# Order of the three passes of a split product: per k, or outermost within a unit and output block

## The chip, the core and the metric

The kernel runs on one core of a Trainium2 chip. The metric is the device time of one execution in microseconds (us), from runs on the chip. TensorE multiplies matrices into the accumulation memory PSUM; VectorE (DVE), ScalarE (ACT) and GpSimd (POOL) work elementwise; SyncE (SP) issues most transfers. A matmul of TensorE has a stationary operand of 128x128 (the weights, brought in by a load instruction of its own) and a moving operand, whose columns stream through.

## The reference, cut to what matters

One inference step of a decoder layer with width 2048, on 272 prompt tokens (16 of them meta tokens) and 64 sample tokens (8 sequences of 8):

```python
xn = rmsnorm(x, g_mix)
z = xn @ w_in + b_in                       # 2048 -> 11,272 columns: q, k, v, gates, o, u, c, b, ga, gb
h, m_state = mlstm_fn(q, k, v, ig, lf)     # 4 heads of 256, per head a 256x256 state
h_a = sigmoid(zo) * h
y_b = zb * conv(zc * zu)                   # width 3, 1024 channels
merged = sigmoid(zga) * (h_a @ p_a) + sigmoid(zgb) * (y_b @ p_b)
x = x + merged @ w_o
u = relu(rmsnorm(x, g_ffn) @ w_up)         # 2048 -> 8192
x = x + (u * u) @ w_down                   # 8192 -> 2048
y = rmsnorm(x, g_final)
```

All arrays are float32. The large products are the ones with w_in, p_a, p_b, w_o, w_up and w_down.

## The kernel before

Each large product is computed with features on PSUM's partitions: the weights are stationary, the activations (336 token columns, or 322 or 320 of them where fewer are needed) are the moving operand. To keep float32 accuracy each operand is split into a high and a low part, which TensorE takes in its faster format float32r: w is w_high + w_low, x is x_high + x_low. The product is then the sum of three: high by high, high weights by low activations, low weights by high activations. Rows of the profile name a matmul as out<-moving,stationary, so these three read `x_high,w_high`, `x_low,w_high` and `x_high,w_low`; in the down product the moving tensors are u_high and u_low, in the product with w_o merged_high and merged_low, with p_a h_a_high and h_a_low, with p_b y_b_high and y_b_low.

Work goes in **units**. A unit is a piece of weights of 512 by 256: four k tiles (UK = 4) of 128 rows and 256 columns, which are two output blocks b of 128. SyncE brings it into one of four slots of `raw` (RING = 4). ScalarE copies it to `w_high` (line 647), VectorE subtracts to get `w_low` (line 1005), and TensorE does 24 matmuls: two blocks by four k by three kinds. These are issued by `blocks`; its helper `product` (line 1543) is what the profile has as the line of all of them. The semaphores of the ring are `landed` (transfer done), `high_done`, `low_done` and `unit_used` (TensorE is through with the slot). `unit` waits for `low_done` once, ahead of its first matmul, and its last matmul increments `unit_used`, on which the splits of the same slot wait.

The units follow in a fixed order, written out by hand: convolution (322 columns, 32 units), four heads (24 units each, four of which are the state times q and not split-product units), eight merge groups (12 units each), the product with w_o (32 units), and four chunks of up and down products (64 units each). Four units accumulate one group of outputs (two in the products with p_a and p_b). `evacuated` tells TensorE that an accumulator is free.

The very first unit has code of its own, `first_unit`, since its inputs come in by halves. It goes through two k at a time; for each such half it runs all high by high matmuls of both output blocks (b0 k0, b0 k1, b1 k0, b1 k1), then four with x_low, then four with w_low. The change doesn't touch it. The last unit of the kernel calls `blocks` for one output block at a time.

Of the kernel before, what the change touches and what calls it, by code (L numbers as in the profile page):

```python
# [29 lines left out]
P = 128  # L30
# [7 lines left out]
UK = 4  # L38
# [5 lines left out]
def build(nc, x_prompt, x_sample, state_C, state_n, state_m, state_conv, meta, g_mix, w_in, b_in,  # L44
# [76 lines left out]
    with ExitStack() as ctx:  # L121
# [3 lines left out]
        def tile(stack, name, shape, dt=F32):  # L125
            return stack.enter_context(nc.sbuf_tensor(name, shape, dt))
# [3 lines left out]
        wh = tile(ctx, "w_high", [P, RING, UK, WPITCH], F32R)  # L130
        wl = tile(ctx, "w_low", [P, RING, UK, WPITCH], F32R)
# [1409 lines left out]
        def _(pe):  # L1541
            def product(out, lhsT, rhs, start=True, stop=True):
                return pe.matmul(out, lhsT, rhs, start=start, stop=stop)  # L1543
# [56 lines left out]
            def blocks(s, acc, rh, rl, kb, c0, first, last, ks=range(UK), bs=range(GB)):  # L1600

                w, n = s % RING, acc.shape[2]
                for b in bs:
                    for k in ks:
                        hi, lo = (t[:, w, k, P * b:P * b + P] for t in (wh, wl))
                        mh, ml = (t[:, kb + k, c0:c0 + n] for t in (rh, rl))
                        product(acc[:, b, :], hi, mh, start=first and k == 0, stop=False)
                        product(acc[:, b, :], hi, ml, start=False, stop=False)
                        ins = product(acc[:, b, :], lo, mh, start=False, stop=last and k == UK - 1)
                return ins  # L1610

            def unit(base, s, acc, rh, rl, kb, c0, first, last):

                pe.wait_ge(low_done, RING + base + s + 1)
                blocks(s, acc, rh, rl, kb, c0, first, last).then_inc(unit_used, 1)
# [86 lines left out]
            with pe.Fori(0, H) as h:  # L1702
                for p in range(UH):
                    g, u, base = ORDER[p], PART[p], U_HEAD + UH * h
                    if g == G_C:
# [5 lines left out]
                        for k in range(NB // 2):  # L1711
                            b = NB // 2 * (u // GB) + k
                            q = qm[:, u % GB, P * b:P * b + P]
                            product(M[2][:, 0:DV], q, wh[:, p % RING, k, 0:GC], start=u == 0 and k == 0, stop=False)
                            ins = product(M[2][:, 0:DV], q, wl[:, p % RING, k, 0:GC], start=False, stop=u == 3 and k == 3)
                        ins.then_inc(unit_used, 1)
                    else:
                        n, c0 = (T, 0) if g in (1, 2) else (TO, T0)
# [14 lines left out]
                    if p == 9:  # L1733
# [5 lines left out]
                        for n, ((k0, nk), (q0, nq, off)) in enumerate(zip(KT, QT)):  # L1739
                            out = M[2][0:nk, off:off + nq] if n < 2 else M[3][0:nk, off - QT[2][2]:off - QT[2][2] + nq]  # L1740
                            for d in range(GB):
                                ins = product(out, kT[:, d, k0:k0 + nk], qT[:, d, q0:q0 + nq], d == 0, d == GB - 1)
                        ins.then_inc(s_sc, 1)
                    if p == 13:
# [3 lines left out]
                        for d in range(GB):  # L1748
                            ins = pe.transpose(M[3][0:NR, P * d:P * d + P], kT[:, d, 2 * P:T], ident[:])  # L1749
                        ins.then_inc(s_vtr, 1)  # L1750

                    if p == 18:
# [5 lines left out]
                        for e in range(GB):  # L1758
# [7 lines left out]
                            for n in (1, 2):  # L1766
                                (k0, nk), (q0, nq, off) = KT[n], QT[n]
                                pe.matmul(out[:, q0 - T0:q0 - T0 + nq], vt[0:nk, n - 1, c], E[0:nk, off:off + nq],  # L1768
                                          start=False, stop=False, skip_group_check=True)
                            pe.matmul(out[:, TP - T0:TO], cq[:, c], fold[:], start=False, stop=True,  # L1770
                                      skip_group_check=True)
                        for n in range(2):
                            ins = product(M[3][:, 0:TO], onesr[:], ksum[:, n, :], n == 0, n == 1)
# [4 lines left out]
                        for d in range(GB):  # L1778
# [8 lines left out]
                            ins = product(out, kwm[:, KR, c], vst[:, 0, :], False, True)  # L1787
                        ins.then_inc(s_cpp, 1)
                    if 19 <= p < 23:

                        i = p - 19
# [4 lines left out]
                        for b in (2 * i, 2 * i + 1):  # L1796
                            pe.wait_ge(s_kwm, (NB + 1) * h + b + 2)
                            for d in range(GB):
                                ins = product(M[b % 2][:, DV * d:DV * d + DV], kwm[:, b % KR, P * d:P * d + P],
                                              vst[:, in_stack[b][0], 0:DV])  # L1800
                            ins.then_inc(s_cup, 1)
                    if p == 23:
                        pe.wait_ge(s_const, NCONST)
                        pe.wait_ge(s_cst, 1 + 8 * h + 7)
                        for n in range(2):
                            ins = product(M[0][0:NB, 0:DK], nsel[:, n, :], kst[:, n, :], n == 0, n == 1)
# [78 lines left out]
            def last_group():  # L1885

                c, jj = NCH - 1, NMG // 2 - 1
                for pair in range(2):
                    pe.wait_ge(evacuated, G_FF + 2 * NMG * c + NMG + 2 * jj + pair + 1)
                    for u in range(NU - pair):  # L1890
                        pe.wait_ge(s_ul, 1 + NMG * c + 2 * u + 2)
                        unit(U_FF + UCH * c + 4 * NMG + 8 * jj, 4 * pair + u, ACC[pair][:, :, 0:TO], uh, ul,
                             UK * u, 0, u == 0, u == NU - 1)
                pe.wait_ge(s_ul, 1 + NMG * c + 2 * NU)
                pe.wait_ge(low_done, RING + U_FF + UCH * c + 4 * NMG + 8 * jj + 8)
                for b in range(GB):
                    blocks(7, ACC[1][:, :, 0:TO], uh, ul, UK * (NU - 1), 0, False, True,
                           bs=(b,)).then_inc(s_lastb, 1)
# [25 lines left out]
            for n, nt in enumerate((P, P, TS)):  # L1924
                ins = pe.matmul(M[0][0:nt, n:n + 1], tmp[:, 1, P * n:P * n + nt], ones[:, 0:1], start=False,
                                stop=n == 2, skip_group_check=True)
# [30 lines left out]
```

## Time and profile before

| | |
|---|---|
| median of 2 runs | 1841.51 us (1840.86 to 1842.17) |
| profiled execution, its own time | 1840.89 us |
| its span, first to last instruction | 1839.1 us |
| TensorE matmuls, weight loads | 12,561 each, busy 99% |
| VectorE, ScalarE, GpSimd busy | 52%, 39%, 2% |
| moved | 292.86 MB, 159 GB/s on average |

The profile is of one execution. PE is TensorE's matmuls, PEld its weight loads, which overlap with them. Matmuls are pipelined: the duration of one is its passage and overlaps with the next one's, so the price of one in a stream is the distance from its start to the start of the next. Starts in the timeline are rounded to 0.01 us.

### The profile page before, as it was taken

The numbers are of one execution on the slowest core, as the hardware profiler recorded it, in microseconds if no ns is written. First come the engines' busy times: TensorE is split into PE (matmuls) and PEld (weight loads), VectorE is DVE, ScalarE is ACT, GpSimd is POOL, SyncE is SP. The second block draws the span as 40 slices with busy tenths as digits, with TensorE's granted clock in tenths as the row PEclk, the third lists the DMA queues.
The fourth block names the chain that finished last, engine by engine and source line by source line (L and its number), as shares of the span: only waits on it lengthen the run. The fifth ranks groups of instructions, "written<-read, shape, count | busy, mean of one in ns | idle before, by whom it ended". The sixth has DMA issues, their size and how long they took to land.

```text
span 1839.1 us, 33621 instructions
## 1 busy us (share of the span) xinstructions
PE 1829.6 (99%) x12561; PEld 1826.2 (99%) x12561; DVE 948.6 (52%) x1078; ACT 708.3 (39%) x863; POOL 40.9 (2%) x87
## 2 busy tenths in 40 slices
PE   9999999999999999999999999999999999999998
PEld 9999999999999999999999999999999999999998
DVE  6665656565644444445565544454445544455543
ACT  6444454544433333333433333333223333233433
POOL 2001000000100000000000000000000000000000
PEclk9999999999999999999999999999999999999999
DMA  8455767685654554544454444445444544444442
GB/s 230 149 137 184 191 193 218 191 228 174 188 152 143 154 150 147 149 156 151 137 156 154 149 148 150 151 144 160 149 148 139 158 150 152 148 154 150 137 158 94
DMA packets 293653, 292.86 MB, mean 159 GB/s; under 512 B 10743, under 2 KB 291223, under 8 KB 293609
## 3 DMA queue, kind: packets, MB, share of 16 engines
q1 hardware_dynamic: 282260, 282.12, 50.6%
q10 hardware_dynamic: 11044, 9.81, 1.6%
q8 instruction: 29, 0.48, 0.1%
q0 software_dynamic: 304, 0.34, 0.1%
q14 instruction: 16, 0.12, 0.0%
HBM read 280.05 MB, written 12.17 MB: 159 GB/s over the span
## 4 chain that ended last, share of the span: by engine, by line
PE 99%; DMA 0%; SPq 0%; ACT 0%; issue 0%
PE ps L1543 98%; PE ps L1881 0%; PE ps L1565 0%; PE ps L1699 0%; PE ps L1698 0%; PE ps L1768 0%; DMA x_tok<-in_meta_tokens_dram 0%; PE ps L1770 0%; SPq L416 0%; PE ps L1761 0%; PE ps L1764 0%; PE ps L1762 0%; PE ps L1816 0%; PE ps L1749 0%; SPq L415 0%; PE ps L1920 0%
## 5 line engine op out<-in xcount | busy, mean ns | idle before, releaser
L1005 DVE TENSOR_TENSOR w_low<-raw,w_high 128x1024 fp32r<-128x1024 f32 x511 | 619.0, 1224 | 587.5 <-ACT w_high L647 584.3
L647 ACT ACTIVATE w_high<-raw 128x1024 fp32r<-128x1024 f32 x511 | 533.2, 1056 | 668.8 <-PE ps L1543 662.4
L1543 PE MATMUL ps<-x_low,w_high 128*128 128x320 f32 (+2 forms) x2432 | 753.2, 310 | 0.0
L1543 PE MATMUL ps<-x_high,w_high 128*128 128x320 f32 (+2 forms) x2432 | 752.3, 310 | 0.1
L1543 PE MATMUL ps<-x_high,w_low 128*128 128x320 f32 (+2 forms) x2432 | 750.9, 309 | 0.0
L1543 PEld LDWEIGHTS ps<-x_high,w_high 128*128 128x128 f32 x2432 | 458.2, 189 | 0.7 <-issue 0.3
L1543 PEld LDWEIGHTS ps<-x_low,w_high 128*128 128x128 f32 x2432 | 458.0, 188 | 0.1
L1543 PEld LDWEIGHTS ps<-x_high,w_low 128*128 128x128 f32 x2432 | 456.1, 188 | 0.0
L1543 PE MATMUL ps<-u_high,w_low 128*128 128x320 f32 x1024 | 316.0, 309 | 0.0
L1543 PE MATMUL ps<-u_high,w_high 128*128 128x320 f32 x1024 | 315.7, 308 | 0.0
L1543 PE MATMUL ps<-u_low,w_high 128*128 128x320 f32 x1024 | 314.6, 307 | 0.0
L1543 PEld LDWEIGHTS ps<-u_low,w_high 128*128 128x128 f32 x1024 | 192.4, 188 | 0.0
L1543 PEld LDWEIGHTS ps<-u_high,w_low 128*128 128x128 f32 x1024 | 192.4, 188 | 0.0
L1543 PEld LDWEIGHTS ps<-u_high,w_high 128*128 128x128 f32 x1024 | 192.2, 188 | 0.0
L1543 PE MATMUL ps<-merged_high,w_low 128*128 128x320 f32 x256 | 79.0, 309 | 0.0
L1543 PE MATMUL ps<-merged_high,w_high 128*128 128x320 f32 x256 | 78.9, 308 | 0.0
L1543 PE MATMUL ps<-merged_low,w_high 128*128 128x320 f32 x256 | 78.7, 307 | 0.0
L937 ACT ACTIVATE u_high<-u_squared 128x640 f32 (+1 forms) x32 | 23.7, 740 | 140.0 <-DVE u_squared L1469 140.0
L1543 PEld LDWEIGHTS ps<-merged_low,w_high 128*128 128x128 f32 x256 | 48.1, 188 | 0.0
L1543 PEld LDWEIGHTS ps<-merged_high,w_low 128*128 128x128 f32 x256 | 48.1, 188 | 0.0
L1543 PEld LDWEIGHTS ps<-merged_high,w_high 128*128 128x128 f32 x256 | 48.0, 188 | 0.0
L1464 DVE SCALAR_TENSOR_TENSOR u_relu<-ps,r_bc 128x640 f32<-128x640 f32 x32 | 26.4, 824 | 40.1 <-PE ps L1543 40.1
(317 smaller groups left out, 1151.7 us busy)
## 6 DMA issues: line engine op xcount, KB each, us to landing
raw<-in_w_in_dram SPq DMA_DIRECT2D x175, 512.0 KB, 3.8
raw<-in_w_up_dram SPq DMA_DIRECT2D x128, 512.0 KB, 3.8
raw<-in_w_down_dram SPq DMA_DIRECT2D x128, 512.0 KB, 3.4
raw<-in_w_o_dram SPq DMA_DIRECT2D x32, 512.0 KB, 3.6
C_state<-in_state_mlstm_C_dram SPq DMA_DIRECT2D x16, 512.0 KB, 6.9
raw<-in_state_mlstm_C_dram SPq DMA_DIRECT2D x16, 512.0 KB, 4.2
out_dram<-C_state ACTq DMA_DIRECT2D x8, 1024.0 KB, 8.0
raw<-in_p_a_dram SPq DMA_DIRECT2D x16, 512.0 KB, 4.5
```

Source lines behind the costliest of these rows:

```text
L647: a.activation(wh[:, s % RING, :, 0:GC], raw[:, s % RING], ACT.Copy).then_inc(high_done, 1)
L937: a.activation(uh[:, ds(GB * j, GB), 0:TO], uq[:], ACT.Copy).then_inc(s_uh, 1)
L1005: v.tensor_tensor(wl[:, s % RING, :, 0:GC], raw[:, s % RING], wh[:, s % RING, :, 0:GC].bitcast(F32), ALU.subtract).then_inc(low_done, 1)
L1464: v.scalar_tensor_tensor(ur[:], ACC[pair][:, :, 0:TO], 0.0, scale_u, ALU.max, ALU.mult) \
L1543: return pe.matmul(out, lhsT, rhs, start=start, stop=stop)
```

## The change

In `blocks`, the loop over k stood outside and the three kinds of product inside. Now the three kinds (passes) stand outside and k inside: for an output block, four matmuls high by high with k = 0 to 3, then four high weights by low activations, then four low weights by high activations. The start flag is on the first matmul of a group as before, the stop flag on the last.

```diff
                 w, n = s % RING, acc.shape[2]
                 for b in bs:
-                    for k in ks:
-                        hi, lo = (t[:, w, k, P * b:P * b + P] for t in (wh, wl))
-                        mh, ml = (t[:, kb + k, c0:c0 + n] for t in (rh, rl))
-                        product(acc[:, b, :], hi, mh, start=first and k == 0, stop=False)
-                        product(acc[:, b, :], hi, ml, start=False, stop=False)
-                        ins = product(acc[:, b, :], lo, mh, start=False, stop=last and k == UK - 1)
+                    for i, (wt, mt) in enumerate(((wh, rh), (wh, rl), (wl, rh))):
+                        for k in ks:
+                            ins = product(acc[:, b, :], wt[:, w, k, P * b:P * b + P], mt[:, kb + k, c0:c0 + n],
+                                          start=first and i == 0 and k == 0, stop=last and i == 2 and k == UK - 1)
                 return ins
```

TensorE's order in a unit of the last down products, before: the row with the waits opens the unit, and the three kinds alternate.

```order
L1543 MATMUL ps<-u_high,w_high 128x320 [waits low_done,u_low_ready]
L1543 MATMUL ps<-u_low,w_high 128x320
L1543 MATMUL ps<-u_high,w_low 128x320
L1543 MATMUL ps<-u_high,w_high 128x320
L1543 MATMUL ps<-u_low,w_high 128x320
```

The same place after the change; "x4" is four matmuls in a row that differ in k alone.

```order
L1543 MATMUL ps<-u_high,w_high 128x320 [waits low_done,u_low_ready]
L1543 MATMUL ps<-u_high,w_high 128x320 x3
L1543 MATMUL ps<-u_low,w_high 128x320 x4
L1543 MATMUL ps<-u_high,w_low 128x320 x4
L1543 MATMUL ps<-u_high,w_high 128x320 x4
```

What moved: the matmuls of a kind now stand together, with the waits still on the first matmul of the unit; the fifth row is the second output block.

TensorE's order at the program's start, `first_unit`, which is the same before and after: its second half (k = 2 and 3), with both output blocks in each group.

```order
L1543 MATMUL ps<-x_high,w_high 128x322 [waits high_done,x_high_ready]
L1543 MATMUL ps<-x_high,w_high 128x322 x3
L1543 MATMUL ps<-x_low,w_high 128x322 [waits x_low_ready]
L1543 MATMUL ps<-x_low,w_high 128x322 x3
L1543 MATMUL ps<-x_high,w_low 128x322 [waits low_done]
L1543 MATMUL ps<-x_high,w_low 128x322 x3
```

Nothing moved here; the place shows that one unit of the kernel before already has its passes outermost. On VectorE, ScalarE and SyncE the orders of the two kernels are the same.

## Rows read from the trace of the kernel before

**Rows 1.** The page: span, busy time, the clock in 40 slices, the chain's shares

```profile
span 1839.1 us, 33621 instructions
PE 1829.6 (99%) x12561; PEld 1826.2 (99%) x12561; DVE 948.6 (52%) x1078; ACT 708.3 (39%) x863; POOL 40.9 (2%) x87
...
PEclk9999999999999999999999999999999999999999
...
PE 99%; DMA 0%; SPq 0%; ACT 0%; issue 0%
PE ps L1543 98%; PE ps L1881 0%; PE ps L1565 0%; PE ps L1699 0%; PE ps L1698 0%; PE ps L1768 0%; DMA x_tok<-in_meta_tokens_dram 0%; PE ps L1770 0%; SPq L416 0%; PE ps L1761 0%; PE ps L1764 0%; PE ps L1762 0%; PE ps L1816 0%; PE ps L1749 0%; SPq L415 0%; PE ps L1920 0%
```

**Rows 2.** All of TensorE's waits: us in total, times, longest

```profile
PE ps L1551 <- POOL ident L541: 1.6, 1, 1.6
PE ps L1553 <- DMA vec_rows<-in_g_mix_dram: 0.3, 1, 0.3
PE ps L1565 <- DMA x_tok<-in_meta_tokens_dram: 0.2, 1, 0.2
```

**Rows 3.** The page's groups: busy us, mean ns of one, idle before and its releaser

```profile
L647 ACT ACTIVATE w_high<-raw 128x1024 fp32r<-128x1024 f32 x511 | 533.2, 1056 | 668.8 <-PE ps L1543 662.4
...
L1543 PE MATMUL ps<-x_high,w_low 128*128 128x320 f32 (+2 forms) x2432 | 750.9, 309 | 0.0
...
L1543 PE MATMUL ps<-u_high,w_low 128*128 128x320 f32 x1024 | 316.0, 309 | 0.0
...
L1543 PE MATMUL ps<-merged_high,w_low 128*128 128x320 f32 x256 | 79.0, 309 | 0.0
```

**Rows 4.** Two stretches of up and down products: busy us (instructions) per engine, clock, DMA

```profile
1200.00:1400.00 200.00, 200.00 (x1372) 200.00 (x1371) 91.13 (x84) 63.54 (x63) 0.00 (x0) 1.00 0.48 152
1400.00:1600.00 200.00, 200.00 (x1372) 200.00 (x1371) 92.30 (x85) 64.09 (x64) 0.00 (x0) 1.00 0.47 150
```

**Rows 5.** TensorE's timeline in a down product: start, duration, instruction

```profile
1501.18 0.31 PE L1543 MATMUL ps<-u_high,w_high 128*128 128x320 f32 x1
1501.32 0.31 PE L1543 MATMUL ps<-u_low,w_high 128*128 128x320 f32 x1
1501.47 0.31 PE L1543 MATMUL ps<-u_high,w_low 128*128 128x320 f32 x1
1501.62 0.31 PE L1543 MATMUL ps<-u_high,w_high 128*128 128x320 f32 x1
1501.76 0.31 PE L1543 MATMUL ps<-u_low,w_high 128*128 128x320 f32 x1
...
1502.93 0.31 PE L1543 MATMUL ps<-u_high,w_high 128*128 128x320 f32 x1
```

**Rows 6.** TensorE's timeline in the second half of `first_unit`, and what follows it

```profile
11.61 0.76 PE L1543 MATMUL ps<-x_high,w_high 128*128 128x322 f32 x4
12.21 0.76 PE L1543 MATMUL ps<-x_low,w_high 128*128 128x322 f32 x4
12.80 0.76 PE L1543 MATMUL ps<-x_high,w_low 128*128 128x322 f32 x4
13.40 0.38 PE L1565 MATMUL ps<-ident,x_tok 128*128 128x128 f32 x2
```

**Rows 7.** TensorE's timeline in the second unit: third and last of 24 matmuls

```profile
14.92 0.31 PE L1543 MATMUL ps<-x_high,w_low 128*128 128x322 f32 x1
...
18.01 0.31 PE L1543 MATMUL ps<-x_high,w_low 128*128 128x322 f32 x1
```

**Rows 8.** TensorE's timeline at a head's state update, and the matmul behind it

```profile
203.99 0.64 PE L1543 MATMUL ps<-v_stack,kw_masked 120*128 120x256 f32 x4
204.46 0.31 PE L1543 MATMUL ps<-x_high,w_high 128*128 128x320 f32 x1
```

## The prediction

> **What bounds the kernel now.** I read the page's summary first, because it decides what kind of question this is. TensorE is at work for 1829.6 of 1839.1 us, its clock row stands at the upper level (2.4 GHz) from end to end, and the chain that ended last is 99% TensorE, 98% of it the one helper line 1543 [rows 1]. The list of TensorE's waits comes next: 1.6, 0.3 and 0.2 us, all three in the first microseconds, and nothing after [rows 2]. So no semaphore, transfer or other engine sets the time after the start. VectorE's splits and ScalarE's splits are fed in a ring, and ScalarE stands idle 668.8 us in front of its splits, released by TensorE: the weights are ready long before they are wanted [rows 3]. What is left is one number: the distance between the starts of two matmuls. (The 310 ns that the groups give as the mean of one matmul is its whole passage; passages overlap, so it isn't the price of one.) The table by stretches gives the price: 1372 matmuls in 200 us, in each of two stretches, so 200/1372 = 145.8 ns for one of 320 columns [rows 4]. The timeline of a block of the down product agrees: from 1501.18 to 1502.93 us are twelve steps in 1.75 us, 145.8 ns [rows 5]. At 2.4 GHz 320 columns are 133.3 ns, so each step carries 12.5 ns that are not columns.
>
> How many matmuls does the change touch? Of the kind low by high the groups have 2432 with x_low, 1024 with u_low, 256 with merged_low [rows 3], and the program has 128 each with h_a_low and y_b_low (eight merge steps, two units each, eight matmuls of each kind in a unit). Sum 3968; eight of them belong to the first unit of all, which has code of its own. So 3960 triples, 11,880 of the 12,561 matmuls [rows 1], and 11,880 x 145.8 ns = 1732 us of the span. One ns per step is 11.9 us, or 0.65%. A verdict beyond 2% (37 us, about what a measurement of this kernel can tell from no change) needs 3.1 ns per step.
>
> **The change part by part.** It removes nothing and adds nothing. Each block still has twelve matmuls of the same widths on the same accumulator, each with its own weight load: the page counts 12,561 loads for 12,561 matmuls [rows 1]. VectorE, ScalarE and SyncE keep their instructions in their order. The wait on low_done stays ahead of the unit, though the low weights are now first needed by the ninth matmul; since TensorE never waits there [rows 2] an unused freedom costs nothing, and the unit is still released by its last matmul, so the ring, the transfers and the evacuations keep their times. The start flag stays on the first matmul of a group and the stop flag on the last. Price of all this: 0 us.
>
> What moves is who follows whom. Before, of three steps one keeps the weights (high by high, then high by low, same k), one changes weights and moving tile (to low by high), and one goes on to the next k. Afterwards all steps inside a pass go to another k, with new weights and another row of the same moving tensor. The question is therefore whether the 12.5 ns of a step depend on its neighbour. The rows bear on it from three sides.
>
> (a) The step that stays. In the old order the step from u_low by w_high to u_high by w_low, from there to the next k, and the one between the two highs can be read apart in the block of [rows 5]. They all read 0.14 or 0.15 us. In particular the step 1501.47 to 1501.62, to the next k with fresh weights, which is of the kind that the new order is made of, is no dearer at this resolution than the step 1501.18 to 1501.32, which keeps its weights. By this the change is worth 0 ns per step, with a resolution of a few ns on one step, and less than one on the sum of a block.
>
> (b) The nearest row for the new order itself: the first unit of the kernel is already written pass by pass (two k instead of four, both output blocks inside a pass). With the clock up it runs three groups of four matmuls with 322 columns at 11.61, 12.21 and 12.80 us, and the next work starts at 13.40: twelve steps in 1.79 us, 149.2 ns [rows 6]. The next unit has the old order at the same width, the same tensors and with the transfers as busy: 21 steps from 14.92 to 18.01 us, 3.09 us, 147.1 ns [rows 7]. The difference is 2.1 ns. Over 11,880 steps that is +25 us. Its last group alone, 12.80 to 13.40, is 150 ns per step, +2.9 ns, +34 us. Against reading this as the price of the order stands that it is one dozen steps, the rounding of the starts (10 ns on 1.79 us is 0.8 ns a step), and that this unit goes back and forth between two output blocks after every second matmul, which the changed code does after twelve.
>
> (c) The state updates of the heads: four matmuls with 256 columns, each with fresh weights and the same moving tensor, from 203.99 to 204.46 us, 117.5 ns each [rows 8]. At 2.4 GHz 256 columns are 106.7 ns, so here a step carries 10.8 ns, 1.7 less than the 12.5 above. If fresh weights and one moving tensor were what makes that, the change would give 1.7 x 11,880 = 20 us back. The rounding of 0.47 us by 0.01 is 2.5 ns a step, so this is a bound and not a finding.
>
> So the neighbour's price lies between -1.7 and +2.9 ns, which is -20 to +34 us. I take 0: (a) is the only view with the same width, tensors and block as the work that is changed, and it holds the very kind of step that becomes common; (b) and (c) differ from the new order in something each. The sum against the profiled execution: 1840.9 us before (span 1839.1 and 1.8 around it), plus 0, is 1840.9; the median of the runs is 1841.5, 0.6 above the profiled one. I forecast 1842 us.
>
> A rule of the Trainium skill speaks against the change. The page TensorE: Matmul & The Clock Gate, Step-by-step, says that loading weights is an instruction apart so that one load can serve many matmuls, since weights mostly stay put. By it the old order, where high by low follows high by high on the same weights, is the one that could be made cheaper, and the new one gives this up. Here the trace has one load per matmul, so nothing of it is being used. The same section says that weights and the moving tile come in through two read ports and do not take bandwidth from each other; by that the order has no price, and the sum is the one above. By its formula for the gap (section Back-to-back issue gap: columns over the clock, and 2.5 ns) a step of 320 columns would be 135.8 ns; the trace has 145.8 and the measurement decides, but the page doesn't say where 10 ns come from, and that is why I don't call (b) impossible.
>
> **The rivals.** *Slower: the repeated weights, or the alternating moving tiles, were worth something.* Place: each step of line 1543's blocks. Price: that of the first unit, 2.1 ns a step, 1841.5 + 25 = 1866 us, and up to 1876 by its last group. Speaks for it: the only place in the trace with passes outermost runs 1.4% slower than its neighbour with all else alike. Against it: (a). It decides for "slower" by the bound from 3.1 ns a step, just over its dearest group. That is the case on the other side.
>
> *Faster: fresh weights with one moving tensor cost less.* Place: the same steps. Price: 1.7 ns a step, 1841.5 - 20 = 1821 us at most, half of that more likely (1831). Speaks for it: [rows 8]. Against it: the rounding, another width and other row counts in the state updates.
>
> *The change does not do what it says,* because loads or matmuls are put into another order or merged when the program is built. The built order shows groups of four where there were single rows, the same number in all, so I give this nothing of its own. A wait taking the place of another can't arise: no wait moved, and [rows 2] has nothing to uncover.
>
> **How the numbers follow.** No change (within 0.4%, 1835 to 1849): 0.57. The slower rival (1849 to 1878): 0.27, most of it near 1866. The faster one (1805 to 1835): 0.11. The remaining 0.05 lies beyond 2%, on either side, nearly all slower. The likeliest time is 1842. The range goes from 1829 to 1870: it holds the first case whole, some 0.2 of the slower one and 0.07 of the faster, 0.84 in all. Its lower end is the middle of the faster rival, its upper end is over the price of the first unit. Beyond 2%: faster 0.01, slower 0.05; a part of the slower rival's upper end (1876 against 1878) adds 0.01 to that. Within 2%: 0.93.
>
> **What the profile of the changed kernel would show.** The count of matmuls and loads stays 12,561. If I am right, a stretch of 200 us in the down products again has 1372 matmuls, within 3, and a block of twelve takes 1.75 us; TensorE's waits stay at three, at the start. If the slower rival is right, the same stretch has 1353 (200 us by 147.9 ns) and each group of four of the timeline takes 0.59 to 0.60 us in place of 0.58. If the faster one is right, it has up to 1388. The idle time of ScalarE ahead of its splits would only follow: shorter or longer with the unit of 24 matmuls, never TensorE's wait. The forecast would be wrong if steps of one kind, say between two rows of one tensor, turned out dearer than they are when other steps stand between them, which (a) can't exclude: there no two of them stand in a row. A second way is a clock below the upper level in some stretch, which would show in the clock row; nothing in the change makes TensorE idle, so I count it in the last 0.05.

## The result and the profile after

| | before | after |
|---|---|---|
| median | 1841.51 us (2 runs, 1840.86 to 1842.17) | 1820.34 us (2 runs, 1820.04 to 1820.64) |
| span of the profiled execution | 1839.1 us | 1818.3 us |
| after / before | | 0.9885, 95% interval 0.9843 to 0.9928 |

The change makes the kernel faster by 1.15%, or 21.2 us; the forecast was 1842 us with a range from 1829 to 1870, and the time lies under it. The gain is under 2%, but clear of no change.

The page of the kernel after answers [rows 1] line by line:

```profile
span 1818.3 us, 33621 instructions
PE 1808.8 (99%) x12561; PEld 1805.1 (99%) x12561; DVE 948.4 (52%) x1078; ACT 707.7 (39%) x863; POOL 40.9 (2%) x87
...
PEclk9999999999999999999999999999999999999999
...
PE 99%; DMA 0%; SPq 0%; ACT 0%; issue 0%
```

As many matmuls, as many weight loads, the same clock, the same bound. TensorE's busy time fell by 20.8 us, which is the whole difference of the spans. Its waits (against [rows 2]):

```profile
PE ps L1551 <- POOL ident L541: 1.6, 1, 1.6
PE ps L1565 <- DMA x_tok<-in_meta_tokens_dram: 0.2, 1, 0.2
```

Of the three waits at the start the one of 0.3 us is not there, and no new one came, so the waits don't account for the gain. The table by stretches (busy us and instructions of PE, PEld, DVE, ACT, POOL; clock; DMA share; GB/s), the last two rows against [rows 4]:

```profile
820.00:920.00 100.00, 100.00 (x708) 100.00 (x707) 54.40 (x59) 40.91 (x52) 0.00 (x0) 1.00 0.50 156
1200.00:1400.00 200.00, 200.00 (x1392) 200.00 (x1391) 93.09 (x85) 64.18 (x65) 0.00 (x0) 1.00 0.48 152
1400.00:1600.00 200.00, 200.00 (x1392) 200.00 (x1391) 93.21 (x87) 64.68 (x65) 0.00 (x0) 1.00 0.48 152
```

1392 matmuls where there were 1372: the price of a step itself fell. The first row is the product with w_o, whose moving tensor is merged: 708 in 100 us, about 141 ns (a count of a stretch is good to one or two). The longer rows mix up products (moving x) and down products (moving u). The timeline shows that these two went different ways. First a down product, one row per group of four, against [rows 5]:

```profile
1500.90 0.73 PE L1543 MATMUL ps<-u_high,w_high 128*128 128x320 f32 x4
1501.47 0.73 PE L1543 MATMUL ps<-u_low,w_high 128*128 128x320 f32 x4
1502.03 0.73 PE L1543 MATMUL ps<-u_high,w_low 128*128 128x320 f32 x4
1502.60 0.73 PE L1543 MATMUL ps<-u_high,w_high 128*128 128x320 f32 x4
```

A block of twelve takes 1.70 us (1500.90 to 1502.60) in place of 1.75, 141.7 ns a step. Now a product from x, at the same width of 320 columns, in a merge group:

```profile
599.89 0.74 PE L1543 MATMUL ps<-x_high,w_high 128*128 128x320 f32 x4
600.48 0.75 PE L1543 MATMUL ps<-x_low,w_high 128*128 128x320 f32 x4
601.06 0.75 PE L1543 MATMUL ps<-x_high,w_low 128*128 128x320 f32 x4
601.65 0.75 PE L1543 MATMUL ps<-x_high,w_high 128*128 128x320 f32 x4
```

Here twelve take 1.76 us, 146.7 ns a step. Before, products of this kind took 146.2 (the table below), so they became dearer. One kind of instruction, one width, one order, and two prices.

For the whole kernel I took, from the starts in the trace (whole ns), the distance from the first matmul of a unit to the first of the next. The means in ns for 24 matmuls, without the first unit of all, which the change doesn't touch:

| units | before | after | together |
|---|---|---|---|
| 128 with moving u, 320 columns | 3502 | 3401 | -12.9 us |
| 32 with merged | 3501 | 3400 | -3.2 us |
| 32 with h_a and y_b | 3503 | 3406 | -3.1 us |
| 32 with x, 336 columns | 3729 | 3581 | -4.7 us |
| 240 with x, 320 columns | 3510 | 3522 | +2.9 us |
| 31 with x, 322 columns | 3559 | 3583 | +0.8 us |

The sum is -20.3 us of the span's -20.8. The first unit of all was 0.5 us shorter in this execution (4315 ns against 4781), with the same code. The question for the experiments: why is the step cheap with u, merged, h_a, y_b and the 336-column slices of x, and dear with its 320-column slices?

### The profile page after: what moved, and what is told of

Its sections match the earlier page's. It is cut to its first block, busy times and chain, and to the rows that moved or that the text cites. A ratio compares the mean times of both kernels' runs of the same rounds, so it can differ in the third digit from the quotient of the medians.

```text
span 1818.3 us, 33621 instructions
## 1 busy us (share of the span) xinstructions
PE 1808.8 (99%) x12561; PEld 1805.1 (99%) x12561; DVE 948.4 (52%) x1078; ACT 707.7 (39%) x863; POOL 40.9 (2%) x87
## 4 chain that ended last, share of the span: by engine, by line
PE 99%; DMA 0%; SPq 0%; ACT 0%; issue 0%
PE ps L1543 98%; PE ps L1879 0%; PE ps L1565 0%; PE ps L1696 0%; PE ps L1697 0%; PE ps L1766 0%; DMA x_tok<-in_meta_tokens_dram 0%; PE ps L1768 0%; SPq L416 0%; PE ps L1759 0%; PE ps L1762 0%; PE ps L1760 0%; PE ps L1814 0%; PE ps L1747 0%; SPq L415 0%; PE ps L1918 0%
## 5 line engine op out<-in xcount | busy, mean ns | idle before, releaser
L1543 PE MATMUL ps<-x_high,w_high 128*128 128x320 f32 (+2 forms) x2432 | 458.0, 310 | 0.0
L1543 PE MATMUL ps<-x_low,w_high 128*128 128x320 f32 (+2 forms) x2432 | 456.4, 309 | 0.0
L1543 PE MATMUL ps<-x_high,w_low 128*128 128x320 f32 (+2 forms) x2432 | 456.2, 309 | 0.0
L1543 PEld LDWEIGHTS ps<-x_low,w_high 128*128 128x128 f32 x2432 | 382.0, 188 | 0.0
L1543 PEld LDWEIGHTS ps<-x_high,w_low 128*128 128x128 f32 x2432 | 381.9, 188 | 0.0
L1543 PEld LDWEIGHTS ps<-x_high,w_high 128*128 128x128 f32 x2432 | 380.7, 188 | 0.8 <-issue 0.3
L1543 PE MATMUL ps<-u_high,w_high 128*128 128x320 f32 x1024 | 186.7, 304 | 0.0
L1543 PE MATMUL ps<-u_low,w_high 128*128 128x320 f32 x1024 | 186.6, 304 | 0.0
L1543 PE MATMUL ps<-u_high,w_low 128*128 128x320 f32 x1024 | 186.6, 304 | 0.0
L1543 PEld LDWEIGHTS ps<-u_high,w_low 128*128 128x128 f32 x1024 | 156.8, 188 | 0.0
```

## The experiments

The place of the operands is the first suspect, since the instructions for u and for x differ in nothing else. No row of a profile shows addresses; the built program does. In it all of w_high, w_low, x_high, x_low, merged, h_a, y_b and u (high and low) start 128 bytes past a multiple of 256. Rows of weights of successive k are 1088 bytes apart and rows of moving tensors 1344; both are 64 more than a multiple of 256. The slices of u start at a row's beginning, so does the 336-column one of x; the 320-column slice of x starts 64 bytes into the row. I call the distance of moving k to weights k, modulo 256 bytes, o: 0 for u, merged, h_a, y_b and the 336-column slice, 64 for the 320-column slice of x, 56 for the 322-column one.

Theory A is that place, B that a repeated load of the same weights costs, C that going back and forth between high and low moving tensor costs. Times of runs with computation are medians next to runs of the kernel before on the same chip (1840.6 to 1840.8 us). The changed kernel was not run again there; by its ratio of 0.9885 it would take 1819.5 us (an estimate), where its own two runs have 1820.3. "Step" is the mean distance of starts in the trace, behind the first steps of a stretch, which can still be uneven. Code of the runs without computation is given in short form. Diffs are against the changed kernel if nothing else is said. Runs are named by the number of their section.

### 1. Repeated addresses, only the distance varied

```python
for d in list(range(0, 136, 8)) + [160, 192, 224, 256, 384, 512]:    # floats
    matmul(ps[2], big[:, 0:128], big[:, 1024:1088])        # 64 columns, a mark
    48 x matmul(ps[bank], big[:, 0:128], big[:, 2048 + d : 2048 + d + 320])
```

> This kernel leaves the whole computation out. It measures the disputed step by itself: 23 stretches of 48 matmuls with 320 columns, each with a weight load of its own, no semaphore and no other engine. Within a stretch every matmul has the same weights and the same moving columns; what differs from stretch to stretch is the distance between their addresses, 8192 bytes plus 0 to 512 bytes in steps of 32, then 640, 768, 896, 1024, 1536 and 2048. In all stretches the same weights are loaded again and again. Theory A (the place of the weights being loaded against the moving columns being read, modulo a small number of bytes, sets the price of a step): the stretches differ, between about 141.7 ns a step (the best units of the changed kernel) and 147 to 150 ns, with a period in the distance. Theory B (a repeated load of the same weights costs extra): all 23 stretches give one and the same step, about as dear as before the change or dearer, 146 ns or more. Theory C (going back and forth between the high and the low moving tensor costs extra): all 23 give one step near 141.7 ns.

All 23 stretches have the same step, 146.7 ns, 352 cycles of 2.4 GHz for 320 columns. The table by stretches, 6.6 us in each of three (d = 0, 16 floats, 384 floats):

```profile
25.50:32.10 6.60, 6.60 (x47) 6.60 (x46) 0.00 (x0) 0.00 (x0) 1.00 0.01 2
39.80:46.40 6.60, 6.60 (x47) 6.60 (x46) 0.00 (x0) 0.00 (x0) 1.00 0.00 0
182.90:189.50 6.60, 6.60 (x47) 6.60 (x46) 0.00 (x0) 0.00 (x0) 1.00 0.00 0
```

Theory A as I had put it, price by distance alone, has fallen, and so has C, which expected 141.7 ns. B expects just this picture. The run also shows that a step of 146.7 ns needs no other engine and no transfer.

### 2. The old order without repeated weights

```diff
-                    for i, (wt, mt) in enumerate(((wh, rh), (wh, rl), (wl, rh))):
-                        for k in ks:
...
+                    seq = [(k, wt, mt) for k in ks for wt, mt in ((wh, rh), (wl, rh), (wh, rl))]
+                    for j, (k, wt, mt) in enumerate(seq):
...
```

> Per k as before the change, but in the order high by high, low weights by high, high weights by low: no step keeps the weights of the one before it. Theory A: the loads read at the same distances from the moving columns as before the change (two of three at the distance of the same k, one at that of the next k), so 1841 us, and 145.8 ns a step in the down products. Theory B (the repeated load costs): as the changed kernel, 1820 us, 141.7 ns in the down products. Theory C (changing between moving tensors costs): two changes of moving tensor in three steps, as before, so 1841 us too.

1840.66 us, ratio to before 0.9999 (0.9988 to 1.001). The mean unit times are those of before to 1 ns (3502 with u, 3510 with x at 320 columns).

```profile
1200.00:1400.00 200.00, 200.00 (x1372) 200.00 (x1371) 90.84 (x84) 63.59 (x63) 0.00 (x0) 1.00 0.48 152
```

Theory B is out: without any repeat the time is the same.

### 3. Two passes

```diff
-                    for i, (wt, mt) in enumerate(((wh, rh), (wh, rl), (wl, rh))):
-                        for k in ks:
...
+                    seq = [(k, wh, mt) for k in ks for mt in (rh, rl)] + [(k, wl, rh) for k in ks]
+                    for j, (k, wt, mt) in enumerate(seq):
...
```

> Two passes in place of three: per k high by high and high weights by low, then all four low by high. One step in three still keeps its weights, as before the change. Theory A: in the down products one load in three reads at the distance of the same k in place of two in three, so about half of the gain there, 143.5 to 144 ns a step, and 1828 to 1836 us. Theory B: no gain, 1841 us. Theory C: moving tensors change in about two of three steps, so a third of the gain at most, 1834 to 1841 us.

1828.57 us, ratio 0.9934 (0.9912 to 0.9957); units with u 3440 ns, 143.3 a step. A unit now has eight steps that stay at the same k and 16 that go to the next, and 8 x 146.7 + 16 x 141.7 is 3440, as if each kind of step had a price of its own. The single steps say otherwise. In the trace the pass with two kinds takes 143.3 ns for a step that stays and 145.0 ns for one that goes on; only the pass of one kind behind it has 141.7. The old order refutes the sum too: 16 x 146.7 + 8 x 141.7 would be 3480, and its units have 3502. So the time is a mixture again, and a step's price depends on the steps around it.

### 4. k backwards

```diff
-                    for i, (wt, mt) in enumerate(((wh, rh), (wh, rl), (wl, rh))):
-                        for k in ks:
...
+                    seq = [(k, wt, mt) for wt, mt in ((wh, rh), (wh, rl), (wl, rh)) for k in reversed(ks)]
+                    for j, (k, wt, mt) in enumerate(seq):
...
```

> Passes outermost as in the changed kernel, but k goes from 3 down to 0 in each. Theory A: each load now reads at the distance of k-1 and not of k+1 against the moving columns, 128 bytes further in the cycle, so the step in the down products leaves 141.7 ns and goes to 144 ns or more, and that of the 320-column products from x changes too, in either direction; time anywhere but 1820, I say 1830 to 1865 us. Theories B and C: nothing changes against the changed kernel, 1820 us, 141.7 ns.

1844.0 us, ratio 1.0018 (1.0007 to 1.0029). Units with u take 3480 ns, those of 320 columns from x 3544 (medians; 145.0 and 147.7 ns a step). This is the decisive case of the first four: passes are outermost, weights never repeat, tensors alternate as rarely as in the changed kernel, and the gain is gone. The passes alone don't help; it matters which way they go through k.

### 5. Walking addresses, alone on TensorE

```python
w(k), m(k) = 1088 * k, 24576 + 1344 * k + o        # bytes; k = 0..3 in a circle, 48 matmuls of 320 columns
# forward with 8 offsets o; backwards with 2; only m walking; only w walking; the old order with 8 offsets
```

> Computation left out, matmuls of 320 columns alone, 32 stretches of 48. Now the addresses walk as in the kernel: weights of k at 1088 k bytes, moving rows at 1344 k bytes, plus an offset o. Stretches 1 to 8: k forward (one pass of the changed kernel) with o = 0, 32, ... 224 bytes; 9, 10: k backwards with o = 0 and 64; 11 to 19: weights fixed, moving rows in steps of 1344, 32, 64, 96, 128, 192, 256, 384, 512 bytes; 20 to 24: moving fixed, weights in steps of 1088, 32, 64, 128, 256 bytes; 25 to 32: the order of the kernel before with the eight offsets. Theory A (it is the place of the weights being loaded against the moving rows that stand before and after it, with k walking): stretch 1 gives 141.7 ns as the down products of the changed kernel, stretch 3 (o = 64) 146.7 as its products from x, stretch 9 gives 145.0, stretches with only one operand walking lie in between or at 146.7, stretch 25 gives 145.8. Theory D (what helps is only that the moving rows advance by other than the same address, whatever the weights do): stretches 1 to 8 are all alike, and 11 is 141.7 too. Theory E (it depended on the other engines or the transfers): all 32 alike.

| stretch | step, ns | in the kernels |
|---|---|---|
| forward, o = 0 | 141.7 | u after: 141.7 |
| forward, o = 64 | 146.7 | 320 columns of x after: 146.7 |
| forward, o = 32, 96 | 145.0, 145.0 | |
| forward, o = 128, 160, 192, 224 | 146.7, 148.3, 143.9, 147.0 | |
| backwards, o = 0; 64 | 145.0; 147.7 | run 4: 145.0; 147.7 |
| old order, o = 0; 64 | 145.8; 146.1 | before: u 145.9; x 146.2 |
| old order, other o | 146.1 to 147.9 | |
| moving rows walk by 1344 or 64, weights fixed | 145.0 | |
| moving rows walk by 128, 256, 384, 512 | 146.7 | |
| moving rows walk by 32, 96; by 192 | 147.2; 147.5 | |
| weights walk by 1088, 32, 64 or 256, moving fixed | 146.7 | |
| weights walk by 128 | 150.0 | |

The rows of the table by stretches for forward o = 0, forward o = 64 and forward o = 160, 6.6 us each; 48, 47 and 47 matmuls have a part in them. A count is good to one, so it can't resolve these differences; the table above is from the starts:

```profile
24.20:30.80 6.60, 6.60 (x48) 6.60 (x47) 0.00 (x0) 0.00 (x0) 1.00 0.01 2
38.20:44.80 6.60, 6.60 (x47) 6.60 (x47) 0.00 (x0) 0.00 (x0) 1.00 0.00 0
59.70:66.30 6.60, 6.60 (x47) 6.60 (x46) 0.00 (x0) 0.00 (x0) 1.00 0.01 2
```

Every price that the kernels have at 320 columns comes back, within 0.3 ns, with nothing but matmuls on the core and constants in the tiles. D (only the advance of the moving rows) and E (other engines) are out: with the same advance o decides between 141.7 and 148.3. Theory A stands in its second form: the price hangs on both addresses and on how they go from one step to the next. It did not foresee everything: walks of one operand alone were to lie at 146.7 or under it, and four of them are over it, up to 150.0. Of all 32 stretches only forward with o = 0 reaches 141.7, and the old order reaches 145.8 at best among its eight offsets: so at these the change was needed for the gain, but places decide what it brings. (The old order with moved tiles was not run in the kernel itself.)

### 6. Weights' pitch of 1024 bytes, in both kernels

```diff
-WPITCH = GC + 16
+WPITCH = GC
```

> The changed kernel with the rows of w_high and w_low 1024 bytes apart in place of 1088. Theory A: the weights of successive k then all have one place modulo 256 bytes while the moving rows still walk by 64, so the constant distance is gone; the down products leave 141.7 ns and the whole goes to 1835 to 1880 us. Theories B and C: 1820 us.

1836.35 us, ratio 0.9977 (0.9967 to 0.9987): within what A expected. Units with u take 3500 ns on average, half of them 3480 and half 3520; the 320-column ones from x fell from 3522 to 3503. Four fifths of the whole gain are gone when the 16 floats of padding between rows of weights are left out.

> The kernel before with the same pitch of 1024 bytes. Theory A: the price per step moves away from 145.8 ns in the down products, most likely up, 1845 to 1890 us. Theories B and C: 1841 us.

1842.80 us, ratio 1.0012 (1.0001 to 1.0022). Here A's direction was right and its size was not (1845 to 1890 us): units with u went from 3502 to 3507 only. That the old order mixes so many pairs of places that another pitch changes little would fit, but no run shows it.

### 7. The changed kernel with u, merged, h_a and y_b moved by 64 bytes

```diff
         sqacc = tile(ctx, "sq_acc", [P, GB, TO])
+        tile(ctx, "shift_rest", [P, 16])
```

Everything that is allocated behind this line moves, these four tensors with it; the units' own steps show what their move did.

> The changed kernel with everything that is allocated behind sq_acc moved on by 64 bytes (one pad of 16 floats): the moving tensors of the down product, of w_o and of the merge (u, merged, h_a, y_b) then stand to the weights, modulo 256 bytes, as the 320-column slices of x do. No instruction is changed. Theory A: these 192 units fall back from 3400 to 3520 ns, the step from 141.7 to 146.7, so +23 us: 1840 to 1846 us, all of the change's gain lost without touching its order. Theories B and C: no change against the changed kernel, 1820 us.

1843.61 us, ratio 1.0016 (1.0007 to 1.0026). All 191 units that could be read have 3520 ns, the number that the 320-column slices of x had all along.

```profile
820.00:920.00 100.00, 100.00 (x684) 100.00 (x684) 52.71 (x57) 39.95 (x50) 0.00 (x0) 1.00 0.47 148
1200.00:1400.00 200.00, 200.00 (x1366) 200.00 (x1365) 90.48 (x83) 63.56 (x63) 0.00 (x0) 1.00 0.47 149
```

684 in the product with w_o where the changed kernel has 708. No instruction differs, one pad does, and the change's whole gain is gone. This is the cause in the kernel itself, with the size foreseen (+23 us; measured +23.3 against 1820.3, or +24 against the estimate for this chip).

### 8. x moved so that its 320-column slices have o = 0

```diff
+        tile(ctx, "shift_x", [P, 48])
         xh = tile(ctx, "x_high", [P, KB, T], F32R)
         xl = tile(ctx, "x_low", [P, KB, T], F32R)
+        tile(ctx, "shift_back", [P, 16])
```

> The changed kernel, with x_high and x_low 192 bytes further on (a pad of 48 floats ahead of them and one of 16 behind, so that all later tiles lie as they did, modulo 256 bytes). The 320-column slices of x, which start 64 bytes into a row, then stand to the weights (modulo 256 bytes) as those of the down product do. Theory A: the 240 units of 320 columns from x fall from 3521 to 3400 ns, 29 us; the 322- and 336-column products (64 units) move by up to 6 ns a step, up to 9 us either way; so 1783 to 1801 us. Theories B and C (repeats, alternation of tensors): no change against the changed kernel, 1820 us.

1817.28 us, ratio 0.9873 (0.9857 to 0.989): a miss by 16 us. Up to the end of the merge, the 320-column units from x did fall, nearly all to between 3400 and 3456 ns. But from the third unit of the up products on they had 3480 (the third itself 3721), and so had those with u, whose place had not changed. The timeline shows where it began, at the one float32 product of the second normalization:

```profile
914.69 0.73 PE L1545 MATMUL ps<-x_high,w_high 128*128 128x320 f32 x4
915.25 0.73 PE L1545 MATMUL ps<-x_low,w_high 128*128 128x320 f32 x4
915.82 0.73 PE L1545 MATMUL ps<-x_high,w_low 128*128 128x320 f32 x4
916.39 0.70 PE L1545 MATMUL ps<-sq_acc,ones 128*128 128x320 f32 x2
916.68 0.98 PE L1545 MATMUL ps<-x_high,w_high 128*128 128x320 f32 x4
917.50 0.74 PE L1545 MATMUL ps<-x_low,w_high 128*128 128x320 f32 x4
918.08 0.74 PE L1545 MATMUL ps<-x_high,w_low 128*128 128x320 f32 x4
918.66 0.74 PE L1545 MATMUL ps<-x_high,w_high 128*128 128x320 f32 x4
```

Ahead of it a group of four takes 0.565 us, behind it 0.58, and it stayed so for 900 us. The same addresses have two steady states. They also bear on the period: the slices of x now lie 256 bytes further from the weights' rows than o = 0 would put them, and act like o = 0.

### 9. How a stretch is entered, and other widths

> Computation left out, matmuls alone, 37 stretches of 48. The run with x shifted had units of 3400 and units of 3480 ns at the very same addresses, so the state in which a stretch is entered may stay on. Stretches 1 to 13: one pass order of k forward, 320 columns, o = 0, entered behind one matmul of 16, 32, ... 288 columns; 14, 15: entered behind one float32 matmul of 64 and 320 columns. If the entry decides, some of these run at 141.7 and some at 145.0 ns; if not, all at 141.7. Stretches 16 to 31: 336, 322, 256 and 512 columns, each at o = 0, 56, 192, 248 bytes: by theory A the width keeps its extra over the column time where the offset is the same, 8.3 ns at o = 0 and 12 to 15 elsewhere. Stretches 32 to 35: 320 columns at o = 16, 32, 48, 240 bytes. Stretch 36: the order of the first unit (two k, two blocks) at 322 columns and o = 56; theory A says 150 ns as in the trace of the kernel before, and 37: the old order at the same place, 147.2.

Forward with o = 0 and 320 columns, by the one matmul in front: behind 16, 64, 80, 96, 112, 128, 160, 192, 224 and 256 columns the step settles at 141.7 ns, behind 32, 48 and 288 columns at 145.0 (142 and 148 in turn). Behind a float32 matmul of 64 columns it is 141.7, behind one of 320 columns 145.0. So the entry decides, though each entry was run once here (64 columns twice, with run 5). Two rows of the table by stretches, 6.4 us each behind 32 and behind 64 columns, show 46 and 48 matmuls (1.0 more is what the two steps give; a count is good to one):

```profile
32.20:38.60 6.40, 6.40 (x46) 6.40 (x45) 0.00 (x0) 0.00 (x0) 1.00 0.00 0
46.30:52.70 6.40, 6.40 (x48) 6.40 (x47) 0.00 (x0) 0.00 (x0) 1.00 0.00 0
```

Widths: over the pure column time, 336 columns at o = 0 carry 8.3 ns, as 320 do; 322 carry 14.3, 256 carry 11.7 and 512 carry 17.2. So my expectation that the extra at o = 0 is the same for all widths failed for three of four. At 320 columns o = 48 also gives 141.7; o = 16, 32 and 240 give 148.3, 145.0 and 147.0. The order of the first unit at its own width and offset gives 150.0 ns, the old order at the same place 147.2, and passes over four k, as in the changed kernel, 148.3.

### 10. One short matmul to change the state

To the kernel with x moved, behind the float32 product:

```diff
                 product(M[0][:, 0:TO], ones[:], sqacc[:, 0, :]).then_inc(s_r2p, 1)
+                pe.matmul(M[1][:, 0:192], xh[:, 0, 0:P], xh[:, 0, 0:192], start=True, stop=True)
```

> The changed kernel with x shifted (as in the run before last but one) and one more matmul, of 192 columns into a free bank, directly behind the float32 product of the second normalization in the first up product. In the shifted run everything before that float32 product ran at 3400 ns a unit and everything behind it (255 units) at 3480; alone on TensorE a float32 matmul of 320 columns left the slow state behind and one of 192 columns the fast one. If the state at entry is the cause, the 255 units go to 3400 ns and 20 us go with them: 1795 to 1799 us. If the slow units come from something in the up and down products themselves (evacuations, ScalarE's and VectorE's splits of u), one short matmul changes nothing: 1817 us.

1796.46 us, ratio 0.9757 (0.9741 to 0.9774). The same place of the timeline:

```profile
916.95 0.73 PE L1545 MATMUL ps<-x_high,w_low 128*128 128x320 f32 x4
917.52 0.70 PE L1545 MATMUL ps<-sq_acc,ones 128*128 128x320 f32 x2
917.81 0.49 PE L1868 MATMUL ps<-x_high 128*128 128x192 f32 x1
918.14 0.76 PE L1545 MATMUL ps<-x_high,w_high 128*128 128x320 f32 x4
918.74 0.73 PE L1545 MATMUL ps<-x_low,w_high 128*128 128x320 f32 x4
919.30 0.73 PE L1545 MATMUL ps<-x_high,w_low 128*128 128x320 f32 x4
```

And of the table by stretches, first for the run with x moved and then for this one:

```profile
1200.00:1400.00 200.00, 200.00 (x1381) 200.00 (x1381) 92.39 (x85) 63.20 (x64) 0.00 (x0) 1.00 0.48 151
```

```profile
1200.00:1400.00 200.00, 200.00 (x1414) 200.00 (x1413) 95.00 (x87) 66.31 (x66) 0.00 (x0) 1.00 0.50 155
```

All units of the up and down products behind it have 3400 ns, to within 1, but the first (3426) and the last of the kernel. One matmul whose result nobody uses takes 20.8 us off. The last run puts the short matmul elsewhere:

```diff
                         pe.wait_ge(s_x1l, 2 * u + 2)
+                        if pair == 0 and u == 0:
+                            pe.matmul(M[1][:, 0:192], xh[:, 0, 0:P], xh[:, 0, 0:192], start=True, stop=True)
```

> The same with the 192-column matmul ahead of each pair of output groups of the up products (16 times, 0.05 to 0.15 us each) and none behind the float32 product. State at entry: slow only up to the second of these, so 1796 to 1801 us, even if one kick alone doesn't do. Something in the products themselves: 1818 to 1820 us.

1799.78 us, ratio 0.9775 (0.9759 to 0.9791), also foreseen: sixteen cost 3.3 us more than one and bring nothing further. This trace shows both states and the change between them within one execution. Behind the float32 product (918.32 us) the groups of four take 0.58 us; behind the next short matmul, but for the first group, 0.565:

```profile
938.58 0.74 PE L1545 MATMUL ps<-x_low,w_high 128*128 128x320 f32 x4
939.16 0.74 PE L1545 MATMUL ps<-x_high,w_low 128*128 128x320 f32 x4
939.73 0.25 PE L1850 MATMUL ps<-x_high 128*128 128x192 f32 x1
939.82 0.76 PE L1545 MATMUL ps<-x_high,w_high 128*128 128x320 f32 x4
940.42 0.73 PE L1545 MATMUL ps<-x_low,w_high 128*128 128x320 f32 x4
940.99 0.73 PE L1545 MATMUL ps<-x_high,w_low 128*128 128x320 f32 x4
941.55 0.73 PE L1545 MATMUL ps<-x_high,w_high 128*128 128x320 f32 x4
```

The kernel with the single short matmul beats both kernels of this study, with 44 us less than the one before on the same chip, though its x, which lies 192 bytes further on (64 back, modulo 256), costs its 336-column slices something (3699 ns a unit against 3581).

## Why the prediction was wrong, point by point

**What bounds the kernel.** Right. TensorE alone, no wait, 11,880 steps, the price of a step times their number. The unit table above accounts for the gain within 0.5 us.

**What doesn't change.** Right but for one small wait: counts, clock and the number of loads are the same; of the waits one of 0.3 us at the start is not there.

**The price of a step's neighbour.** This is the step that failed: "I take 0: (a) is the only view with the same width, tensors and block". It measured -1.7 ns on average (-20.3 us over 11,880), and that average is made of -4.2 with u, merged, h_a and y_b, -6.2 with 336 columns of x, +0.5 with 320 and +1.0 with 322. View (a) read the single steps of a mixture, and read them rightly: in the down products of the kernel before, the step to the next k takes 146.2 ns on average, and the two that stay at the same k 146.4 and 145.1. Run 3 and run 8 show why that can't do: the price isn't a property of one step, it depends on the steps around it and even on the state in which a long stretch was entered. The last paragraph of the prediction named this gap (no two such steps stand in a row there) and gave it no weight. The rule that a step to the next k keeps its price when it stands among others of its kind was the assumption that broke: 146.2 ns in the mixture, 141.7 in the changed kernel.

**View (b), the first unit.** Read rightly, 149.2 ns against 147.1, and it comes back in run 9 as 150.0 against 147.2. But it was the price of its own order at its own slice: two k and back again. Run 9 writes all twelve to one output and still has 150.0, so the change of output block, which was the doubt stated, isn't needed for it; the walk of the addresses is. For its own width the view had the sign right: the 322-column units of the changed kernel became dearer, by 1.0 ns a step. Carried over to the other places it was wrong.

**View (c), the state updates, and the rival "faster".** The time came out near its number, 1821 at most, and that was luck, for its reason is wrong. It said that fresh weights with one moving tensor are cheap. Run 5 has a fixed moving tile with walking weights: 146.7 ns, no gain. And the 10.8 ns over the column time were rounding and an edge: over all 48 such steps inside the head updates the trace of before has 119.3 ns, 12.6 over 106.7.

**The rule that spoke against the change.** Keeping the weights is worth nothing here (run 2), and with 320 columns the step ranges from 141.7 to 150.0 ns by addresses alone (run 5). Of the Trainium skill's page TensorE: Matmul & The Clock Gate, section Step-by-step, the rule that one load can serve many matmuls found nothing to act on. Its other sentence, that loading the next tile's weights takes no read bandwidth from the running matmul, is neither confirmed nor refuted here; the prediction's step from it to "the order has no price" is what the runs refute.

**What the profile would show.** "1388 for the faster rival" was near, 1392 came. That all kinds of moving tensor would go the same way was taken for granted and was wrong.

**The range.** It left out the lower part of a bound that the rows gave (-20 us), because the faster rival had 0.11. Three views that disagreed by 4.6 ns on a price that is paid 11,880 times called for a range from 1821 up; the measured 1820.3 lies just under even that.

## What to carry to other kernels

In a kernel that is nothing but a stream of matmuls, measure the start-to-start distance per kind of operand and compare kinds with the same width; a difference can come from addresses alone, and a pad of a few floats is the experiment. Don't price a new order by single steps of an old one: a small kernel with nothing but the address pattern gave every price that was tried within 0.3 ns. And after each odd matmul in such a stream look whether the step behind it is the one ahead of it.

## What the runs showed of the hardware

- With float32r operands of 128 by 128 and 320 columns at 2.4 GHz, the distance of two matmuls was 141.7, 145.0, 146.7, 148.3 or 150.0 ns according to the addresses of weights and moving columns modulo 256 bytes and their walk, with no semaphore, transfer or other engine involved (340 to 360 cycles for 320 columns); 143.9, 147.2 and others lay between. Always the same addresses: 146.7, at each of 23 distances.
- The pattern of o = 0 (both operands going 64 bytes on, modulo 256, with the moving row at the place of its own weights) has two steady states, 141.7 and 145.0 ns. One matmul ahead of the stretch decides (run 9), and in the kernel with x moved the slow state lasted for the remaining 900 us (run 8); one more matmul of 192 columns ended it (run 10). Unit borders and the start and stop of accumulation groups did not change it. At o = 48 the step was 141.7 ns too (run 9, one entry).
- Why this is so, I can't say. That the load of the next weights gets in the way of the moving columns would be a guess: run 1 shows that distance alone doesn't do it, and forward o = 16, 48 and 64 (148.3, 141.7 and 146.7 ns) follow no simple rule. The inner cause stays open. That the period is 256 bytes rests on few points and not on a scan: o = 0 and o = 128 differ (run 5), a slice 256 bytes further on acts like o = 0 (run 8), and moving rows that walk by 1344 or by 64 bytes have one price (run 5).
